# Six places of another order of casts and tiles in a two-block transformer kernel

**Trace summary.** How to read it: one execution, slowest core, us unless ns; L and a number is a source line. 1 busy time by engine, 2 the same in 40 slices (tenths; PEclk the granted TensorE clock), 3 DMA queues, 4 the chain that set the end, 5 groups by cost and what they waited for, 6 DMA issues and landing times.

```text
span 2694.8 us, 32816 instructions
## 1 busy us (share of the span) xinstructions
PE 2521.3 (94%) x12483; PEld 2119.2 (79%) x12483; DVE 1583.5 (59%) x2530; ACT 980.2 (36%) x1585; POOL 1297.6 (48%) x666
## 2 busy tenths in 40 slices
PE   6999888799999799999989999999998999999998
PEld 4776665478878477778868999999998888888885
DVE  2134533645420562423258898899864598898985
ACT  3244644422222343542233333443432333333333
POOL 2360051234445233314533688555577676776761
PEclk9997896899999899999999999999999999999999
DMA  4320020245543222102322698799999899999992
GB/s 183 126 94 1 17 86 24 86 172 187 187 141 102 86 86 71 63 32 99 111 66 69 207 313 300 258 295 295 304 338 340 306 349 355 354 349 361 343 353 75
DMA packets 201788, 511.01 MB, mean 190 GB/s; under 512 B 17184, under 2 KB 100128, under 8 KB 199200
## 3 DMA queue, kind: packets, MB, share of 16 engines
q1 hardware_dynamic: 112176, 339.26, 35.7%
q0 software_dynamic: 36864, 134.23, 14.1%
q10 hardware_dynamic: 52592, 35.41, 4.2%
HBM read 456.41 MB, written 52.43 MB: 189 GB/s over the span
## 4 chain that ended last, share of the span: by engine, by line
PE 81%; DVE 6%; POOL 5%; ACT 3%; DMA 2%; issue 1%; ACTq 0%; SPq 0%; DVEq 0%
PE bank L1835 67%; PE bank L2285 3%; PE bank L1934 3%; POOL weight_split L750 2%; PE bank_and L1835 2%; DMA ring<-weights 1%; POOL weight_split L738 1%; POOL arena L761 1%; PE bank L1924 1%; PE bank_and L1815 1%; DVE rstd L1269 1%; PE bank L1910 1%; PE bank_and L1910 1%; ACT weight_split L855 1%; DVE rms L1272 1%
## 5 line engine op out<-in xcount | busy, mean ns | idle before, releaser
L1835 PE MATMUL bank<-h_split,weight_split 128*128 128x384 f32 (+1 forms) x5640 | 1166.9, 365 | 72.1 <-DVE h_split L1257 25.1
L1835 PEld LDWEIGHTS bank<-h_split,weight_split 128*128 128x128 f32 x5640 | 1018.6, 190 | 197.8 <-issue 55.2
L738 POOL TENSOR_TENSOR weight_split<-ring,weight_split 128x1024 fp32r<-128x1024 f32 x185 | 451.1, 2440 | 922.7 <-ACT weight_split L855 922.6
L1835 PE MATMUL bank<-late_weight_split,weighted_split 128*128 128x512 f32 x2268 | 531.0, 396 | 1.8 <-DVE weighted_split L1752 1.8
L1835 PEld LDWEIGHTS bank<-late_weight_split,weighted_split 128*128 128x128 f32 x2268 | 427.4, 189 | 105.4 <-issue 2.2
L761 POOL DMA_INDIRECT arena<-weights,arena x256 | 323.9, 1265 | 172.7 <-DVE arena L1605 125.5
L750 POOL TENSOR_TENSOR weight_split<-ring,weight_split 128x1024 fp32r<-128x1024 f32 x129 | 310.0, 2404 | 76.6 <-ACT weight_split L1157 74.9
L1157 ACT ACTIVATE weight_split<-ring 128x1024 fp32r<-128x1024 f32 x130 | 137.7, 1060 | 406.7 <-PE bank L1835 367.7
L855 ACT ACTIVATE weight_split<-ring 128x1024 fp32r<-128x1024 f32 x185 | 194.6, 1052 | 235.5 <-PE bank L1835 211.9
L1157 ACT ACTIVATE late_weight_split<-ring 128x1024 fp32r<-128x1024 f32 x126 | 133.7, 1061 | 296.0 <-PE bank L1835 295.2
L750 POOL TENSOR_TENSOR late_weight_split<-ring,late_weight_split 128x1024 fp32r<-128x1024 f32 x63 | 163.4, 2594 | 141.3 <-ACT late_weight_split L1157 141.2
(11 more groups left out here) (322 smaller groups left out, 2804.1 us busy)
## 6 DMA issues: line engine op xcount, KB each, us to landing
ring<-weights SPq DMA_DIRECT2D x497, 512.0 KB, 4.3
expert_acts<-arena SPq DMA_DIRECT2D x128, 192.0 KB, 4.2
gates_spread<-arena ACTq DMA_DIRECT2D x24, 1024.0 KB, 9.7
arena<-gates_spread SPq DMA_DIRECT2D x16, 1536.0 KB, 10.5
arena<-expert_acts SPq DMA_DIRECT2D x128, 192.0 KB, 7.4
arena<-weights,arena POOLq DMA_INDIRECT x256, 7.1
xT<-x_t ACTq DMA_DIRECT2D x8, 256.0 KB, 5.0
arena<-bias_sel ACTq DMA_DIRECT2D x1, 2048.0 KB, 7.6
```

The costliest lines, as they stand in the source:

```text
L738: nc.gpsimd.tensor_tensor(w_split[:, (count - 1) % 2, 1, :], ring[:, n % RING, :], w_split[:, (count - 1) % 2, 0, :], ALU.subtract).then_i ...
L1835: ins = mm(*args, start=start, stop=stop)
```

**Old kernel.**

- median of 3 runs: 2694.9 us (2692.78 to 2695.16)
- the profiled execution's own time: 2696.63 us
- its span in the profile: 2694.8 us
- TensorE matmul busy: 2521.3 us, 94%
- VectorE busy: 1583.5 us, 59%
- ScalarE busy: 980.2 us, 36%
- GpSimd busy: 1297.6 us, 48%
- mean granted TensorE clock: 0.958

**Task.**

```python
# first block, mixer
blocks = concat(ch[:, :-1], ch[:, 1:]) + pe           # 31 blocks of 32 tokens, 2 groups
kcmp, vcmp = gelu(flat @ w1) @ w2                      # compression, w1 is 2048 x 128, for K and for V
# h @ w_in gives q, k, v, gates and 3 x 512 columns of the convolution
# merged = concat(rmsnorm(attention out) , rmsnorm(convolution out));  return merged @ w_out
x = x + rmsnorm(h, norms[l, 1])
# first block, memory
k, v = split(rmsnorm(mem) @ wkv);  q = rmsnorm(x) @ wq
# second block
proj = h @ w_in        # conv'd q and k, v of the recurrent branch (vb), v of the band branch (va), gates i and f
lf = log_sigmoid(f);  a = cumsum(lf)                   # four rows of 512
...
```

**Patch.** Raw compression tiles are streamed in pairs with a dense tile between pairs, instead of four with two dense tiles between. The first output tile does its convolution half before the transposes of the attention's output. One more weight tile is cast ahead of the memory's high parts, for the first two output tiles. One memory projection comes before the sum over partitions. In the second block the first three vb tiles are cast ahead of two convolution outputs, and the row functions (Abs, Exp, Ln) come behind the vb evacuations, the last Exp behind the first va evacuation.

```diff
@@ -135,10 +135,11 @@
     for j in range(4):
         for c in (1816, 2328, 1304):
             out.append(tile_k(w_in[:, c + j * P:c + (j + 1) * P]))
-            if 3 * j + (1816, 2328, 1304).index(c) in (2, 4):
-                w = i["cmp_v_w1" if j else "cmp_k_w1"][0]
+            n = 3 * j + (1816, 2328, 1304).index(c) - 2
+            if n in range(4):
+                w = i["cmp_v_w1" if n // 2 else "cmp_k_w1"][0]
                 one = w.reshape(4, 8, HD, P).transpose(0, 2, 1, 3).reshape(4, HD, 1024)
-                out.append(np.concatenate([one, one], axis=1))
+                out.append(np.concatenate([one, one], axis=1)[n % 2 * 2:n % 2 * 2 + 2])
     out.append(token_tiles(np.pad(w_in[:, 896:1304], ((0, 0), (0, 104)))))
     out.append(tile_k(i["w_out"][0]))
     out.append(tile_k(i["mem_wkv"][0][:, :256]))
@@ -180,7 +181,7 @@
 
 
 
-KINDS = ("S" * 11 + "RRRRSSRRRR" + "S" * 11 + "S" * (8 + 8) + "SSAAA" * 4 + "SSAA" * (KF - 4) + "S" * 24
+KINDS = ("S" * 11 + "RRSRRSRRSRR" + "S" * 10 + "S" * (8 + 8) + "SSAAA" * 4 + "SSAA" * (KF - 4) + "S" * 24
          + "S" * (8 + 1 + 4 + 4 + 4 + 8) + "SSS" * KD + "S" * (8 + 16))
 
 
@@ -843,6 +844,10 @@
                 upto = tile_of[j] + 1
                 if ahead and upto < len(split_tiles) and split_tiles[upto] <= split_tiles[upto - 1] + 4:
                     upto += 1
+                cast_upto(upto)
+
+            def cast_upto(upto):
+
                 while w_count[0] < min(upto, len(split_tiles)):
                     s = w_count[0]
                     w_count[0] += 1
@@ -899,24 +904,22 @@
             for k in range(8):
                 take(j + k, qk[:, k, :], scale=QS if k < 4 else 1.0)
             j = first["conv"]
-            for k in range(3):
+            for k in range(6):
                 take(j + k, conv[:, k, :])
-            take(j + 3, conv[:, 3, :])
-            take(j + 4, conv[:, 4, :])
-            weight_high(j + 5, ahead=0)
+            weight_high(j + 6, ahead=0)
             act_e.wait_ge(cmp_hidden, 2)
             for kv in range(2):
                 for g in range(2):
                     a.activation(hid_rows[0:NCMP, 2 * kv + g, :], bank[6 - g][0:NCMP, kv * P:(kv + 1) * P],
                                  ACT.Gelu_apprx_tanh).then_inc(cmp_gelu, 1)
-            take(j + 5, conv[:, 5, :])
+            take(j + 6, conv[:, 6, :])
             act_e.wait_ge(cmp_turned, 1)
             act_e.wait_ge(cmp_zeroed, 1)
             turned_hid = bank[4][:, 0:P].rearrange("p (a c) -> p a c", a=4)[:, :, 0:NCMP]
             a.activation(hid[:, 0, :, 0:NCMP], turned_hid[:, 0:2], ACT.Copy)
             a.activation(hid_four[:, :, :, 0:NCMP], turned_hid[:, 2:4].unsqueeze(2).to_broadcast([P, 2, 4, NCMP]),
                          ACT.Copy).then_inc(cmp_turned_out, 1)
-            take(j + 6, conv[:, 6, :])
+            take(j + 7, conv[:, 7, :])
             act_e.wait_ge(cmp_kv, 1)
             for g in range(2):
                 rows_ = slice(g * HD, (g + 1) * HD)
@@ -925,7 +928,7 @@
                 rows_ = slice(32 * n, 32 * n + 32)
                 a.activation(vcmp_diag[rows_, :, n, :], bank[2][rows_, 128:256].rearrange("p (g d) -> p g d", g=2),
                              ACT.Copy).then_inc(cmp_done, 1)
-            for k in range(7, 12):
+            for k in range(8, 12):
                 take(j + k, conv[:, k, :])
 
             def square_conv(k):
@@ -988,8 +991,14 @@
                              scale=sm("gn_nsa", c)).then_inc(o_high, 1)
             act_e.wait_ge(mem_loaded, 16)
             norm(2, lambda k: memT[:, k, :], D, NM)
-            take_and_norm(3, "w_out", yT, between=lambda k: [high(2, c, m_split[:, 0, c, :], NM)
-                                                             for c in range(4 * k, 4 * k + 4) if k < 2])
+            def memory_highs(k):
+
+                if k < 2:
+                    weight_high(first["w_out"] + k + 1)
+                    for c in range(4 * k, 4 * k + 4):
+                        high(2, c, m_split[:, 0, c, :], NM)
+
+            take_and_norm(3, "w_out", yT, between=memory_highs)
             before_ = lambda k: act_e.wait_ge(normed, plain_norms[3] + k + 1)
             for k in range(2):
                 take(first["mk"] + k, mk[:, k, :], n=NM)
@@ -1042,13 +1051,9 @@
                 if k >= 2:
                     conv2_silu(k - 2)
             take(first["if"], row_i, ACT.Identity, m=BH, bias=sm("b_if", 0, 1, BH))
+            cast_upto(tile_of[first["vb"]])
             conv2_silu(6)
             conv2_silu(7)
-
-            act_e.wait_ge(f_row, 1)
-            link(a.activation(row_a, row_f, ACT.Abs))
-            link(a.activation(row_a, row_a, ACT.Exp, scale=-1.0))
-            a.activation(row_a, row_a, ACT.Ln, bias=eps[0:BH, 1:2]).then_inc(rows_ln, 1)
             act_e.wait_ge(ones_ready, 1)
             for t in range(NT):
                 j = first["vb"] + t
@@ -1056,10 +1061,15 @@
                 act_e.wait_ge(proj_done, j + 1)
                 a.activation(vb[:, t, :, 0:P], bank[bank_of[j]][:, :].rearrange("p (h d) -> p h d", h=BH),
                              ACT.Copy).then_inc(evac_act, 1)
-            act_e.wait_ge(rows_m, 1)
-            a.activation(row_f, row_f, ACT.Exp, scale=-1.0).then_inc(rows_exp, 1)
+            act_e.wait_ge(f_row, 1)
+            link(a.activation(row_a, row_f, ACT.Abs))
+            link(a.activation(row_a, row_a, ACT.Exp, scale=-1.0))
+            a.activation(row_a, row_a, ACT.Ln, bias=eps[0:BH, 1:2]).then_inc(rows_ln, 1)
             for t in range(NT):
                 take(first["va"] + t, va[:, t, :])
+                if t == 0:
+                    act_e.wait_ge(rows_m, 1)
+                    a.activation(row_f, row_f, ACT.Exp, scale=-1.0).then_inc(rows_exp, 1)
 
             def take_mrow(h):
                 act_e.wait_ge(mrow_done, h + 1)
@@ -1973,9 +1983,9 @@
 
             pe.wait_ge(cmp_pe_ready, 4)
             for kv in range(2):
-                if kv:
-                    dense(2, h_split)
                 for j in range(32):
+                    if j % 16 == 0 and (kv or j):
+                        dense(1, h_split)
                     if j % 8 == 0:
                         w = weight()
                     w1 = w[:, (j % 8) * P:(j % 8 + 1) * P]
@@ -2001,7 +2011,7 @@
                 last = mm(bank[2][:, 128 + g * HD:128 + (g + 1) * HD], hid_four[:, g].rearrange("p a b -> p (a b)"),
                           sm("w2v", 0, HD), start=True, stop=True)
             last.then_inc(cmp_kv, 1)
-            dense(5, h_split)
+            dense(4, h_split)
 
             def nsa_head(i):
                 return nsa_unit(i)[1]
@@ -2070,26 +2080,39 @@
             pe.wait_ge(cmp_shifted, NT)
             attend(U_SEL, G_SEL, 32, NH, nsa_q, lambda i: nsa_k(i, 0, 0), causal_blocks, nsa_head,
                    lambda i, c: nsa_v(i, 0, c))
-            for c in range(4):
-                for t in range(NT):
-                    if c == 0:
-                        pe.wait_ge(o_normed, t + 1)
-                    last = nc.tensor.transpose(bank[(6, 7, 2, 3)[c]][:, t * P:(t + 1) * P],
-                                               o_tok[:, t, c * P:(c + 1) * P], ident)
-                last.then_inc(o_turned, 1)
+            def turn_merged():
+
+                for c in range(4):
+                    for t in range(NT):
+                        if c == 0:
+                            pe.wait_ge(o_normed, t + 1)
+                        last = nc.tensor.transpose(bank[(6, 7, 2, 3)[c]][:, t * P:(t + 1) * P],
+                                                   o_tok[:, t, c * P:(c + 1) * P], ident)
+                    last.then_inc(o_turned, 1)
+
+            def first_merged(k):
+
+                if k < 4:
+                    pe.wait_ge(low_ready, split_base[1] + k + 1)
+                    return
+                if k == 4:
+                    turn_merged()
+                pe.wait_ge(o_low, k - 3)
+
+            pe.wait_ge(logits_ready, U_MEM)
             for m in range(8):
                 w = weight()
 
                 chunks = [([w[:, part, k * P:(k + 1) * P] for part in range(2)],
                            [merged[:, part, k, :] if k < 4 else conv_split[:, k - 4, 1 + part, :] for part in range(2)])
                           for k in (4, 5, 6, 7, 0, 1, 2, 3)]
-                project(chunks, ready=(lambda k: pe.wait_ge(low_ready, split_base[1] + k + 1) if k < 4 else
-                                       pe.wait_ge(o_low, k - 3)) if m == 0 else None)
+                project(chunks, ready=first_merged if m == 0 else None)
                 release(1)
                 if m == 0:
                     norm(2, NM)
+            dense(1, m_split, ready=after_split(2), n=NM)
             sum_over_partitions(3)
-            dense(2, m_split, ready=after_split(2), n=NM)
+            dense(1, m_split, n=NM)
             token_major(m_split, NM, tiles=2, per=4)
             norm(4)
             dense(2, h_split, ready=after_split(4))
```

**Estimate beforehand.** TensorE was taken to bound the kernel nearly everywhere, so only its idle or slow-clock time could be gained: 7.6 + 4.5 + 6.4 - 0.5 + 2 = 20 us, less 1.5 us, giving 2676.5 us; range 2669 to 2686 us.

**After the run.** The kernel needs nearly the same time, 0.35% less.

The changed kernel takes 2689.68 us (median of 20 runs, 2680.29 to 2703.09) against 2696.12 us (median of 20, 2686.96 to 2714.84). The ratio is 0.9965, with a 95% interval of 0.9948 to 0.9981: faster by 0.35%, about 9.4 us, and between 5 and 14 us by the interval. (The two medians alone lie 6.4 us apart, inside that interval.) The forecast was 2676.5 us, 18.4 us under the time before that it started from.

What follows compares the result with a forecast made beforehand.

Steps and rivals of the forecast that it cites:

- Compression: Compression, 102 to 130 us: a dense tile after every two raw ones brings all 7.6 us back.
- First output tile: First output tile: the convolution half fits into TensorE's 5.05 us idle before the transposes, gaining about 4.5 us.
- Casts ahead of the memory's high parts: Third output tile, 338 to 350 us: an earlier cast frees 3.5 us idle and 2.9 us slow clock, 6.4 us.
- waits that reappear: Whole kernel: 1.5 us taken off the summed gain of 20 us for waits coming back.
- A dense tile ahead of the partition sum: Memory's partition sum: the 2.68 us wait is filled, but the sum may come 0.5 us later; minus 0.5 us.
- Row functions behind the value evacuations: Second block: 4.6 us idle and 1.7 us slow clock go, some 3.3 us waiting comes; net gain 2 us.

**Why the prediction was wrong.**

The forecast was -18.4 us, and 20 us by its sum; the measured gain is 9.4 us (5 to 14). The direction and three of five terms were right.

**Compression, -7.6 us forecast, -7.3 measured.** Raw tiles come in pairs with a dense tile between, so the dense tile's load, cast and low half run behind other work. TensorE's idle time from 102 to 130 us fell from 5.0 us to nothing and its mean granted clock rose from 0.88 to 1.0. With that part alone the stage took 71.8 us instead of 78.9, and the kernel was faster by 0.47% (0.20 to 0.74%). Its median, 2689.29 us, is that of the whole change, 2689.68 us. So this part is the main cause of the measured gain; the other four add up to -4.9 us by their stages, which the timed runs don't show.

**First output tile, -4.5 forecast, -4.7 measured.** The convolution half ran in the idle stretch before the transposes. No run tried this part alone; it is read from its stage, from the reciprocal of the attention's norm to the memory's square sums. That took 11.5 us before, and 6.7 or 6.8 us in the four kernels traced with the new order. The kernel with the new compression order alone keeps the old order here and took 10.4 us, with less slow clock; against it the gain is 3.7 us. So about 1 us of the 4.7 is clock, and the close match with 4.5 is in part luck.

**Casts ahead of the memory's high parts, -6.4 forecast, +0.6 measured. This is the step that failed:** "An earlier cast frees both, 6.4 us." The third output tile waited 3.50 us for its weights in the kernel before, with slow matmuls behind, and the forecast gave all of it back. I followed ScalarE, which casts the high part, and forgot that the tile also needs its low half from GpSimd, whose order has an addition of squares in front of the fourth tile's. That addition waits for VectorE's last memory low part. So the third tile's 3.50 us wait went and 5.40 us came one tile later, with the slow clock (4.47 us for a half that takes 2.95) behind it.

With the cast put back the wait returned to the third tile, the fourth had none, and the stretch was 1.6 us shorter. There the fourth tile started 21.0 us after the memory's square sums began, with its low half ready only 0.9 us earlier; in the changed kernel it started after 21.2 us. So the third tile's wait was nearly all slack: behind it stood the fourth tile's low half, and at most 0.9 us was to be gained ahead of that tile. The rest of the 1.6 us is the slow clock, which now comes behind the fourth tile's start. With the cast kept and the addition moved behind the low half, the fourth tile's wait fell to 0.99 us. So both the place and the reason of the new wait are shown. The size was uncertain too: the slow clock behind the wait, put at 2.9 us, took 2.8 us in that trace and 1.7 us in two others with the same wait; that is why the first pair of profiles shows +0.6 and not +1.6. The 1.5 us taken off for waits that reappear compare with the 7.0 us by which this term missed.

A second effect is seen in the traces only: the earlier low half falls onto VectorE's work on the memory, where an instruction of 0.48 us took 2.63 us while GpSimd ran its 2.39 us one. With the cast put back GpSimd's low half met another VectorE instruction, and stretched it from 0.42 to 1.32 us. From VectorE's first product of this norm to the end of its last low part it is 10.4 us in the changed kernel and 9.3 us with the cast put back. So the low parts are 1.1 us later, about what the two stretches (2.15 and 0.90 us) differ by. ScalarE's earlier cast of 1.04 us isn't the reason: the first memory high part starts 0.52 us after VectorE's first product in both, and VectorE's one wait for a later high part is 1.18 and 1.17 us. The Trainium skill, "SBUF — State Buffer", section "SBUF: two separate sides", says that VectorE instructions with two SBUF inputs and GpSimd's share an exclusive port pair held for a whole instruction. The 2.63 us instruction, which starts 0.04 us after GpSimd's and ends 0.28 us after it, agrees with that.

**A dense tile ahead of the partition sum, +0.5 forecast, +1.6 in the first pair of profiles.** The forecast was that the filled wait gains nothing, since the reciprocal behind the sum sets the pace, and that the sum comes 0.5 us later. It comes no later (2.7 us after the last output tile's evacuation begins, against 2.6), but the stretch to the next norm's reciprocal took 30.1 us against 28.5. With the sum alone put back it took 30.0 us, so this order isn't shown to cost anything. The 1.5 us are the last value tile: it took 4.63 or 4.64 us at a granted clock of 0.62 in three of six traces, behind 2.04, 2.57 and 3.07 us of idle time, and 3.11 or 3.12 us at 1.00 in the other three, behind 1.69, 1.70 and 1.97 us. Whether the order or chance made the longer idle times stays open.

**Row functions behind the value evacuations, -2 forecast, -2.4 measured.** The 4.6 us of idle time went, and 3.10 us came back at the second tile of the band branch's values (va), where the forecast had 3.3: the functions now hold ScalarE ahead of its cast. No run tried this part alone, but in the kernel with the new compression order only, which keeps the old order here, the stage took 89.5 us as before, and in the four kernels traced with the new order 87.0 or 87.1 us.

The remaining error lies in the range, 2669 to 2686 us. It took the kernel before as one fixed time, from three runs within 2.4 us, and the 20 runs spread over 28 us (2686.96 to 2714.84). The spread goes with TensorE's clock: over the changed kernel's 20 runs span and mean granted clock correlate at -0.94, from 2678.4 us at 0.963 to 2701.2 us at 0.953. The first pair of profiles alone would have told a wrong story, with 9.2 us gained in the window attention and 7.7 us lost in the band attention, both in stages that the change leaves alone.

**What to carry to other kernels.**

A wait for a weight tile is gone only when every engine that prepares it is free of the older wait: follow the cast, then the low half, then what stands ahead of each in its own engine's order, one tile further than the one that waits now. Interleaving tiles that need preparation with tiles that don't gave back the whole gap here, 7.3 us of 7.6, and its worth could be read from the windows before. Compare touched stages between two traces, and learn the spread of the untouched ones before a difference of a few microseconds is explained.

**What the runs showed of the hardware.**

The granted clock stayed at its lower level, 1.2 GHz (0.50), for stretches of 10 to 30 us in which the profile shows TensorE busy throughout. In the kernel before it is 0.50 from 200 to 230 us, behind 4.3 us of idle time between 180 and 200 us; in the changed one it returned to 1.0 about 20 us after it fell:

```profile
200.00:210.00 10.00, 10.00 (x43) 7.08 (x43) 3.67 (x18) 5.88 (x23) 0.00 (x0) 0.50 0.04 16
210.00:220.00 10.00, 10.00 (x38) 6.39 (x38) 1.97 (x9) 4.31 (x13) 0.00 (x0) 0.50 0.01 2
220.00:230.00 10.00, 10.00 (x41) 7.18 (x41) 2.92 (x11) 4.57 (x12) 0.00 (x0) 0.50 0.00 0
230.00:240.00 10.00, 10.00 (x61) 8.04 (x62) 3.13 (x12) 5.43 (x16) 0.00 (x0) 0.75 0.00 0
```

```profile
194.00:204.00 10.00, 10.00 (x44) 6.94 (x43) 3.54 (x16) 5.64 (x23) 0.00 (x0) 0.50 0.02 8
204.00:214.00 10.00, 10.00 (x55) 6.60 (x55) 2.86 (x12) 5.90 (x19) 0.00 (x0) 0.75 0.01 2
214.00:224.00 10.00, 10.00 (x79) 7.86 (x78) 5.15 (x19) 6.90 (x20) 0.00 (x0) 1.00 0.00 0
```

The instructions are the same: the softmax with its short matmuls and transposes, which TensorE and ScalarE hand to each other. How soon the clock rises there differs from execution to execution, and makes up to 14 us of the window attention (65.5 to 79.7 us) and 11 us of the band attention (61.3 to 72.2 us). Why it rises at one time and not at another stays open.
